# A mixer layer on eight cores: the attention's loads split, two blocks of state tables turned inside the attention, and the output weights loaded and split during the state space part

### What is the reference?

```python
def mixer_layer(x, p, seq_start, conv_buf, h0, s0_re, s0_im, k_past, v_past):
    hN = rms_norm(x, p['norm_g'])
    z = hN @ p['w_in']
    xa, ga, u, gb, q, k, v, gc = jnp.split(z, SPLITS, axis=-1)
    ...
    ya = ha.astype(x.dtype) * jax.nn.silu(ga)
    yb, s_re, s_im = s5_ssm(u, s0_re, s0_im, p['lam_re'], p['lam_im'], p['log_dt'],
                            p['b_re'], p['b_im'], p['c_re'], p['c_im'], p['d'])
    yb = jax.nn.gelu(yb)
    yb = yb * jax.nn.sigmoid(yb @ p['glu_w'].astype(jnp.float32) + p['glu_b'].astype(jnp.float32))
    yb = yb.astype(x.dtype) * jax.nn.silu(gb)
    ...
        outs = [dilated_attn_prompt(q, k, v, w, dl, slopes) for w, dl in DILATED]
    ...
    yc = combine_dilations(outs).reshape(n, t, D_ATT).astype(x.dtype) * jax.nn.silu(gc)
    og = p['out_g']
    y = jnp.concatenate([rms_norm(ya, og[:D_LRU]),
                         rms_norm(yb, og[D_LRU:D_LRU + D_SSM]),
                         rms_norm(yc, og[D_LRU + D_SSM:])], axis=-1)
    x = x + y @ p['w_out']
```

### What does the change do?

The far keys (`kT`) are loaded in three pieces in place of one: the nearest piece (`mid_loads`) at once, the two others when SyncE visits tiles 3 and 4; each bias table has a semaphore of its own, and GpSimd's first gather waits for the nearest piece alone. The cached keys are loaded at tiles 6 and 7. Of the far table GpSimd computes 12 of 16 groups, VectorE the last 4. Blocks 0 and 1 of the tables are transposed by TensorE in visits 12 and 13 of the attention, ahead of the weighing of tiles 10 and 11, and copied back by ScalarE. The store of the last tile's output is issued in `ssm`. Output weights 0 to 3 are loaded once the sample's scores have read the cached keys, 4 to 7 behind the gate's weights; ScalarE splits 0 to 3 during the state space part, 4 to 6 ahead of its `inverse(0)`, and 7 in the gate. In the gate ScalarE runs a one-element Sigmoid where it had waited for the weights and split 3 of them. VectorE's lows 1 and 2 move from the gate's end to the output stage.

```diff
-CACHE_LOADS = {3: CACHE_HALVES[0], 5: CACHE_HALVES[1]}
+CACHE_LOADS = {6: CACHE_HALVES[0], 7: CACHE_HALVES[1]}
+FAR_LOADS = {3: 0, 4: 1}
...
-HIGHS_AHEAD, LOWS_AHEAD = 5, 3
+WO_FIRST, HIGHS_IN_HISTORY, LOWS_AHEAD = 4, 7, 1
...
+TURNED_AHEAD = 2
+BY_POOL = 3
...
+def last_far_table(v, keep, hist, down_w, temp, tabled):
+
+    down_c, far = keep["tables"]["down_c"], tokens_down(hist["lags_z"])
+    gs = slice(BY_POOL * PICK // P, GROUPS)
+    v.tensor_tensor(far[:, gs], far_part(down_c[:, 0], "c", gs), far_part(down_w[:, 0], "b", gs), ALU.mult).then_inc(tabled, 1)
+    v.tensor_tensor(temp, far_part(down_c[:, 1], "c", gs), far_part(down_w[:, 1], "b", gs), ALU.mult).then_inc(tabled, 1)
+    v.wait_ge(tabled, 2)
+    v.tensor_tensor(far[:, gs], far[:, gs], temp, ALU.add).then_inc(tabled, 1)
...
-    for g in range(0, GROUPS, n):
+    for g in range(0, BY_POOL * n, n):
...
+MID = HALO - 4 * P
+
+
+def mid_loads(sp, t, early):
 
     near = HALO - P
-    kT, bias = early["kT"], early["bias"]
-    sp.dma_start(kT[:, :, 0:near], t["kT_all"][:, :, 0:near]).then_inc(early["far_loaded"], 16)
-    sp.dma_start(bias[:, 2], t["bias_p"][:, 2]).then_inc(early["far_loaded"], 16)
-    sp.dma_start(early["bias16"][:], t["bias16"]).then_inc(early["far_loaded"], 16)
+    sp.dma_start(early["kT"][:, :, MID:near], t["kT_all"][:, :, MID:near]).then_inc(early["mid_loaded"], 16)
+    sp.dma_start(early["bias"][:, 2], t["bias_p"][:, 2]).then_inc(early["bias2_loaded"], 16)
+
+
+def far_load(sp, t, early, half):
+
+    at = slice(half * MID // 2, (half + 1) * MID // 2)
+    sp.dma_start(early["kT"][:, :, at], t["kT_all"][:, :, at]).then_inc(early["far_loaded"], 16)
+    if half:
+        sp.dma_start(early["bias16"][:], t["bias16"]).then_inc(early["bias16_loaded"], 16)
...
             pool.wait_ge(near_loaded, 16)
-            pool.wait_ge(far_loaded, 48)
+            pool.wait_ge(mid_loaded, 16)
...
+            def turn_tables(b):
+
+                pe.wait_ge(scored, HEADS * len(TILES))
+                pe.wait_ge(tabled, 3 * (b + 2))
+                for x, of in enumerate(("table_h", "lags_z")):
+                    for n in range(PICK // P):
+                        at = (b * PICK // P + n) * P
+                        last = pe.transpose(s_ps[:, x, b * PICK + n * P:b * PICK + (n + 1) * P], hist[of][:, at:at + P], keep["ident"][:])
+                last.then_inc(tables_turned, 1)
+
             def visit(tile, back):
                 if back is not None:
                     turn(back)
+                if back is not None and back.u >= len(TILES) - TURNED_AHEAD:
+                    turn_tables(back.u - len(TILES) + TURNED_AHEAD)
                 if tile is not None:
                     score(tile)
                 if back is not None:
...
             for at in CACHE_HALVES:
                 sp.dma_start(late["cache"][:, 1, at], t["cache_v"][:, at]).then_inc(late["v_cached"], 16)
+            sp.wait_ge(sample.s_done, PAIRS)
+            for k in range(WO_FIRST):
+                load_w_out(k, late["wo_first_loaded"])
...
-            sample.stores(sp)
+            sp.wait_ge(sample.o_done, 1)
...
-            for k in range(KT):
-                sp.dma_start(late["cache"].rearrange("p j n -> p (j n)")[:, k * D:(k + 1) * D], t["w_out"][:, k]).then_inc(late["wo_loaded"], 16)
+            for k in range(WO_FIRST, KT):
+                load_w_out(k, late["wo_loaded"])
+            sample.stores(sp)
...
+            act.wait_ge(hist_done, HPAIRS)
+            act.wait_ge(late["wo_first_loaded"], 16 * WO_FIRST)
+            for k in range(WO_FIRST):
+                out_weight_high(act, late, k)
             sample.copy_out(act)
             act.wait_ge(dm_loaded, 16 * CH)
             act.activation(y_sq.rearrange("p c n -> p (c n)"), yaT.rearrange("p c n -> p (c n)"), ACT.Square).then_inc(ya_squared, 1)
             act.wait_ge(ya_set, 2)
+            act.wait_ge(late["wo_loaded"], 16 * (KT - WO_FIRST))
+            for k in range(WO_FIRST, HIGHS_IN_HISTORY):
+                out_weight_high(act, late, k)
...
                 if m == 0:
-                    act.wait_ge(late["wo_loaded"], 16 * KT)
-                    for k in range(HIGHS_AHEAD - 2):
-                        out_weight_high(act, late, k)
+                    act.activation(warm[0:rows], eps[0:rows], ACT.Sigmoid)
...
-            for k in range(HIGHS_AHEAD - 2, HIGHS_AHEAD):
+            for k in range(HIGHS_IN_HISTORY, KT):
                 out_weight_high(act, late, k)
...
             highs_ab(0)
-            for k in range(HIGHS_AHEAD, AB):
-                out_weight_high(act, late, k)
             highs_ab(1)
             weigh_levels(0, 0, 0)
             highs_ab(2)
-            for k in ATT_ROWS:
-                out_weight_high(act, late, k)
```

More of the change, by code:

```diff
@@ L1421, in out_weight_places @@
         return f.sb("wo_hi", [P, KT, D], F32R), f.sb("wo_lo", [P, KT, D], F32R)
-HIGHS_AHEAD, LOWS_AHEAD = 5, 3
+WO_FIRST, HIGHS_IN_HISTORY, LOWS_AHEAD = 4, 7, 1
+assert WO_FIRST * D <= CACHE and HIGHS_IN_HISTORY * D <= HT * D_SSM
 def out_weight_high(act, late, k):
@@ L1458, in table_of_tile_before, with far_part @@
         nc.gpsimd.tensor_tensor(out, a, b, op).then_inc(shifted, 1)
+TURNED_AHEAD = 2
+BY_POOL = 3
+def far_part(x, of, gs):
+    count = gs.stop - gs.start
+    if of == "c":
+        return x[:, gs].rearrange("p g (o c) -> p g o c", o=1).broadcast_to([P, count, TBL, CH])
+    return x[:, gs].rearrange("p g (b o) -> p g b o", o=1).broadcast_to([P, count, TBL, CH])
+def last_far_table(v, keep, hist, down_w, temp, tabled):
[5 more added lines that the diff above has]
+    v.tensor_tensor(far[:, gs], far[:, gs], temp, ALU.add).then_inc(tabled, 1)
 def history_tables(nc, pool, keep, hist, down_w, tabled):
@@ L1473, in history_tables @@
     temp = hist["turn_pick"][:].rearrange("p (g b c) -> p g b c", g=n, b=TBL)
[L1475 to L1479, removed]
+    part = far_part
     every = slice(0, GROUPS)
@@ L1520, in first_loads @@
     load_v(sp, t, early, TILES[1])
-def far_loads(sp, t, early):
+MID = HALO - 4 * P
+def mid_loads(sp, t, early):
     near = HALO - P
-    kT, bias = early["kT"], early["bias"]
-    sp.dma_start(kT[:, :, 0:near], t["kT_all"][:, :, 0:near]).then_inc(early["far_loaded"], 16)
-    sp.dma_start(bias[:, 2], t["bias_p"][:, 2]).then_inc(early["far_loaded"], 16)
-    sp.dma_start(early["bias16"][:], t["bias16"]).then_inc(early["far_loaded"], 16)
+    sp.dma_start(early["kT"][:, :, MID:near], t["kT_all"][:, :, MID:near]).then_inc(early["mid_loaded"], 16)
[5 more added lines that the diff above has]
+        sp.dma_start(early["bias16"][:], t["bias16"]).then_inc(early["bias16_loaded"], 16)
 def over(x, n):
@@ L1539, in power, with store_o @@
     return pw[:, x].rearrange("p n (g o) -> p g n o", o=1)[:, :, n:n + 1].broadcast_to([P, GROUPS, 1, GC])
+def store_o(sp, t, late, back):
+    s = back.u % UNROLL
+    for e in range(LANES if back.wide else 1):
+        rows = slice(e * Q16, (e + 1) * Q16) if back.wide else slice(0, P)
+        sp.dma_start(t["o_all"][back.level][back.rows(e), :], late["o"][rows, s]).then_inc(late["o_stored"][s], 16)
 def attend(nc, t, keep, late, early, hist):
@@ L1558, in attend @@
         o_ps = f.ps("o_ps", [P, 512])
-        near_loaded, far_loaded, first_loaded, bias0_loaded, bias1_loaded = (
-            early[n] for n in ("near_loaded", "far_loaded", "first_loaded", "bias0_loaded", "bias1_loaded"))
+        near_loaded, mid_loaded, far_loaded, first_loaded = (early[n] for n in ("near_loaded", "mid_loaded", "far_loaded", "first_loaded"))
+        bias0_loaded, bias1_loaded, bias2_loaded, bias16_loaded = (early[f"bias{n}_loaded"] for n in (0, 1, 2, 16))
         weighed, shifted, tabled = early["weighed"], f.sem("shifted"), f.sem("tabled")
+        last_tabled, tables_turned = f.sem("last_tabled"), f.sem("tables_turned")
         v_loaded = [early[f"v_loaded{j}"] for j in range(SLOTS)]
@@ L1583, in _ @@
             sp.dma_start(t["lru_s"], early["h_s"]).then_inc(keep["state_stored"], 16)
-            far_loads(sp, t, early)
+            mid_loads(sp, t, early)
             def visit(tile, back):
@@ L1597, in visit @@
                     load_v(sp, t, early, tile)
+                if tile is not None and tile.u in FAR_LOADS:
+                    far_load(sp, t, early, FAR_LOADS[tile.u])
                 if tile is not None and tile.u == len(TILES) - 2:
@@ L1604, in visit @@
                     sp.dma_start(late["cache"][:, 0, at], t["cache_kT"][:, at]).then_inc(late["k_cached"], 16)
-                if back is not None:
+                if back is not None and back.u < len(TILES) - 1:
                     sp.wait_ge(o_out, back.u + 1)
[L1607 to L1610, removed]
+                    store_o(sp, t, late, back)
             visits(visit)
@@ L1631, in _ @@
                 if tile.wide:
+                    pool.wait_ge(far_loaded, 32)
                     at = slice(tile.start, tile.start + LANES)
@@ L1735, in visit @@
```

(56 more changed lines are left out.)

### What does the profiler show before the change?

How to read it: one execution, slowest core, us unless ns; L and a number is a source line. 1 busy time by engine, 2 the same in 40 slices (tenths; PEclk the granted TensorE clock), 3 DMA queues, 4 the chain that set the end, 5 groups by cost and what they waited for, 6 DMA issues and landing times. The chain is left out here.

```text
span 857.3 us, 13651 instructions; the slowest of 8 cores (846.6 to 857.3 us)
## 1 busy us (share of the span) xinstructions
PE 782.0 (91%) x5037; PEld 651.7 (76%) x5037; DVE 514.6 (60%) x1078; ACT 453.4 (53%) x886; POOL 281.1 (33%) x461
## 2 busy tenths in 40 slices
PE   4979899999999999999999899997799798984997
PEld 4879888888888888888888588756686585662783
DVE  4569788464655736647457492256365189457764
ACT  5878888274472653744625571546365134076431
POOL 0022333600388888840000000007569596000000
PEclk9989999999999999999999999997699699996999
DMA  8575443303314134042025270019748740470432
GB/s 249 192 223 179 148 148 111 114 17 138 110 38 148 45 104 132 16 148 85 25 68 160 86 150 18 16 32 258 235 149 255 205 127 7 58 224 8 139 107 107
DMA packets 50095, 102.50 MB, mean 120 GB/s; under 512 B 10586, under 2 KB 35890, under 8 KB 47066
## 3 DMA queue, kind: packets, MB, share of 16 engines
q1 hardware_dynamic: 50028, 101.63, 39.4%
HBM read 81.39 MB, written 19.62 MB: 118 GB/s over the span
## 5 line engine op out<-in xcount | busy, mean ns | idle before, releaser
L790 PE MATMUL tok_ps<-w_hi,x_hi 128*128 128x512 f32 (+2 forms) x512 | 198.4, 388 | 0.0
L791 PE MATMUL tok_ps<-w_lo,x_hi 128*128 128x512 f32 (+2 forms) x512 | 192.7, 376 | 0.0
L792 PE MATMUL tok_ps<-w_hi,x_lo 128*128 128x512 f32 (+2 forms) x512 | 191.7, 374 | 0.0
L765 PE MATMUL ch_ps<-x_hi,w_hi 128*128 128x256 f32 (+1 forms) x432 | 130.1, 301 | 11.5 <-DVE w_lo L1048 11.4
L766 PE MATMUL ch_ps<-x_lo,w_hi 128*128 128x256 f32 (+1 forms) x432 | 122.8, 284 | 0.0
L767 PE MATMUL ch_ps<-x_hi,w_lo 128*128 128x256 f32 (+1 forms) x432 | 122.7, 284 | 0.0
L942 ACT ACTIVATE z<-tok_ps,rs 128x1024 f32<-128x1024 f32 (+2 forms) x38 | 34.0, 907 | 162.4 <-PE tok_ps L792 137.2
L792 PEld LDWEIGHTS tok_ps<-w_hi,x_lo 128*128 128x128 f32 (+1 forms) x512 | 94.3, 184 | 21.6
L791 PEld LDWEIGHTS tok_ps<-w_lo,x_hi 128*128 128x128 f32 (+1 forms) x512 | 94.5, 185 | 20.4
L790 PEld LDWEIGHTS tok_ps<-w_hi,x_hi 128*128 128x128 f32 (+1 forms) x512 | 94.2, 184 | 20.6
L1096 DVE SCALAR_TENSOR_TENSOR xc<-yaT_xa,few,xc 128x256 f32<-128x256 f32 x144 | 83.2, 581 | 29.4 <-ACT xc L911 24.6
(11 more groups left out here) (385 smaller groups left out, 1620.3 us busy)
## 6 DMA issues: line engine op xcount, KB each, us to landing
x_tok<-in_x_tok SPq DMA_DIRECT2D x32, 512.0 KB, 8.5
x_raw<-in_xT SPq DMA_DIRECT2D x15, 1024.0 KB, 6.7
w_ring<-in_w_hist SPq DMA_DIRECT2D x11, 384.0 KB, 4.3
s_cache<-in_w_out SPq DMA_DIRECT2D x8, 512.0 KB, 9.5
mid_v_all<-z SPq DMA_DIRECT2D x20, 192.0 KB, 2.5
mid_kT_all<-kT_stage SPq DMA_DIRECT2D x20, 192.0 KB, 5.8
v_tiles<-mid_v_all SPq DMA_DIRECT2D x20, 192.0 KB, 7.5
mid_u_hist<-z SPq DMA_DIRECT2D x28, 128.0 KB, 2.1
```

Source lines behind the costliest of these rows:

```text
L765: pe.matmul(out, w_hi[:, k, cols], xh[:, k, 0:n], start=(k == 0), stop=False)
L790: pe.matmul(out, xh, w_hi[:, k, c0:c1], start=(k == 0), stop=False)
L791: pe.matmul(out, xh, w_lo[:, k, c0:c1], start=False, stop=False)
L792: last = pe.matmul(out, xl, w_hi[:, k, c0:c1], start=False, stop=(k == KT - 1))
```

### What were the times without the change?

| what | value |
|---|---|
| time, median of 3 | 862.95 us |
| profiled execution | 859.09 us, span 857.3 us on its slowest core (846.6 to 857.3 over the cores) |
| TensorE busy | 782.0 us (91%) |
| VectorE, ScalarE, GpSimd busy | 514.6, 453.4, 281.1 us |
| 580 to 600 us (attention, level 0) | TensorE 16.24 of 20 us, clock 0.74, DMA share 1.00, 252 GB/s |
| 600 to 620 us (into level 1) | TensorE 13.69, clock 0.65, DMA share 0.74 |
| 660 to 680 us (end of attention) | TensorE 12.74, clock 0.77 |
| 700 to 720 us (state space part) | VectorE 19.59, DMA share 0.00 |
| 740 to 760 us (its end) | TensorE 20.00, ScalarE 7.98, 206 GB/s |
| 760 to 780, 780 to 800 us (gate, start of the output) | TensorE 12.85 and 11.21, clock 0.83 and 0.57 |

### What did the forecast say?

Stages run one behind another, each judged by its last wait, TensorE pacing attention: -6.3 - 5 + 1 + 2 - 2 + 5 - 6 - 1.5 = -12.8 us, so about 849 us; 8 in 10 between 840 and 858 us.

### Faster or slower?

Run time went down by 0.66%.

The changed kernel takes 854.83 us (median of 5 runs, 853.85 to 856.68) against 860.8 us of the kernel before in the same measurement: ratio 0.9934, 95% interval 0.991 to 0.9958. It is faster by some 6 us, under half of the 12.8 us that were forecast; the time lies inside the range that was given, 840 to 858 us. Medians are over all runs, ratios and intervals over the fast ones alone (in some executions of any kernel the cores of one die have a lower clock and take longer), so a ratio need not be the quotient of two medians.

The account below looks back on a forecast made before the run.

Parts of the forecast that it names:

- The wait at level 1 goes, -6.3 us: Attention, step to level 1: TensorE's 6.31 us idle for GpSimd's gather goes once the near piece is waited for alone: -6.3 us.
- The slow work behind it goes, -5 us: Attention behind that wait: four groups at the lower clock, together about 6 us over full clock, mostly go: -5 us.
- values compete with the far keys, +1 us: Attention: the far pieces, now loaded later, compete with the values of tiles 4 and 5: +1 us.
- the transposes at the tail, +2 us: Attention's tail: 16 transposes and their wait for GpSimd's table stand ahead of weighing tiles 10 and 11: +2 us.
- The state space part starts 2 us nearer, not 4.4 us: State space start: loses two table blocks, 4.4 us of TensorE; VectorE and u's gathering wait elsewhere: -2 us, earlier barrier included.
- ScalarE waits for weights 4 to 7 ahead of the logarithm, +5 us: State space end: ScalarE waits for weights landing about 753 us, plus three 1 us splits, before `inverse(0)`: +5 us.
- The gate, -6 us and -1.5 us at its end: Gate: ScalarE's 3.05 us wait, 2.95 us splits, most of a table load go: -6 us; one split, two lows fewer: -1.5 us.
- The output stage, 0: Output stage: stays bound by TensorE, no change in time.

### Why was the prediction half right?

Forecast were 12.8 us less, "about 849 us" (862.95 us less 12.8 is 850.2 us, so that number stood a microsecond too low); measured were 6.0 us less, 854.8 us, and a ratio of 0.9908 in place of 0.9934 in a second measurement. Two steps failed. The gate was to give 6 us up to its Sigmoid and gave 2.3 us (3.0 us up to the first, 0.7 us lost up to the last), and the far keys loaded late were to cost the attention 1 us and cost some 3 us. That the time fell inside the range is no proof of the sum. The main cause of the measured outcome is that the split loads remove the wait for all far keys at the attention's level 1: with the attention's loads alone put back (far keys in one piece, cached keys early) the kernel took 860.45 us, a ratio of 0.9973 to the kernel before, TensorE waited 6.14 us for GpSimd's gather again, and the attention grew by 7.4 us in the mean of the cores.

Point by point:

- **The wait at level 1 goes, -6.3 us.** Right: from the attention's start to its first score on gathered keys the cores need 6.5 us less (26.3 to 19.8 us, mean of 8).
- **The slow work behind it goes, -5 us; values compete with the far keys, +1 us; the transposes at the tail, +2 us.** Together -2 us were forecast for the rest of the attention and +0.3 us came (65.0 to 65.3 us). The slow work did go: the weighing behind the first gathered score takes 2.89 us, not 5.38 us, and from VectorE's scoring of tile 4 to that of tile 5 it is 5.6 us in place of 9.3 us once the stores are issued ahead of the far keys: -3.7 us, so the 5 us were too many. The tail was sized well: with no tables turned in the attention the stretch from level 1 to its end is 1.8 us shorter (1.0 to 2.4 us over four executions to compare with). The step that failed is the +1 us, in size and in mechanism. With the change TensorE waits for no values at tiles 4 to 8, and 0.9 us for them once later (1.2 us in the second execution), behind the cached keys. What waits are the stores of finished tiles: they are issued right behind the pieces of far keys (1.15 MB each) and of cached keys (1.25 MB each), and VectorE needs their slot four tiles later. VectorE's wait for them rose from 1.8 to 8.0 us; with the stores issued first it was 2.4 us, and tiles 4 to 8 took 22.4 us, where the change takes 25.2 to 25.4 us: some 3 us, not 1. These sizes add up to +1 us, and +0.3 us was measured; the rest stays open.
- **The state space part starts 2 us nearer, not 4.4 us.** Right in its ground: VectorE and ScalarE wait for u, and ScalarE's copies had filled just that wait. On one core it waits 3.00 us for u with two table blocks turned ahead, and not at all with none, and the part takes as long either way. The 1.8 us that came at the start are the shorter border (3.1 to 1.3 us from the attention's last copy to the first transpose of a table), which stays with all tables turned behind it. The likely ground is the store of the last tile: on the slowest core of the profile before SyncE issued it by 678.7 us, ahead of the barrier and of the first transpose at 680.04 us, and on that of the profile after from 679.59 us on, behind the first transpose at 676.67 us; no run put it back alone. As the tables cost about 2 us in the attention, that part of the change alone is a loss of about 2 us.
- **ScalarE waits for weights 4 to 7 ahead of the logarithm, +5 us.** Right: +5.0 us (13.3 to 18.3 us). Three splits are 2.95 us of it. The other 2 us are the wait: TensorE's product for the logarithm ends 11.9 us behind the square's start on every core in both profiles, the last weights land 14.0 us behind it in the mean (12.6 to 16.0 us). With wait and splits moved into the gate, and nothing else, the stretch is 13.7 us and the kernel took 852.0 us, beside 856.71 us for the change.
- **The gate, -6 us and -1.5 us at its end.** The largest miss. From the last Gelu to the first output matmul came -4.4 us (27.7 to 23.3 us): -3.0 us to the first Sigmoid on data, +0.7 us to the last one, -2.1 us behind. The 6 us were ScalarE's wait for weights (3.05 us), its three splits (2.95 us) and most of a table load (1.28 us) as the slowest core showed them, nearly in full and as if ScalarE were alone. That failed twice. The wait of one core was not that of all: from the last Gelu to the first Sigmoid on data the slowest core needed 8.9 us, the eight cores 5.7 to 10.6 us and 7.4 us in the mean; with the three splits in the gate and the weights landed it is 5.8 us, so the mean wait was 1.6 us. And the Sigmoid also needs VectorE's sum of TensorE's product: in the profile before that product ended at 767.1 us, VectorE's 0.69 us for the sum could have followed, and the Sigmoid began at 771.4 us, so at most 3.6 us were to be had on that core. In the profile after ScalarE is ready early and waits 2.39 us for that sum, and 1.3 us in the mean of the cores.
- **The output stage, 0.** Right: 64.9 and 65.0 us.

The two stretches that missed, the rest of the attention and the gate, explain 2.3 us and 3.1 us (7.5 forecast, 4.4 measured), and the start of the state space part 0.7 us (2 forecast, 1.3 measured): 6.1 us, against 6.4 us between the forecast and the mean of the cores. The move of the output weights as a whole is worth nothing: put back alone, it gave 854.62 us and a mean span of 846.0 us against 846.6 us: the +5 us ahead of the logarithm and the -4.4 us in the gate cancel.

"DMA: Bandwidth & Descriptors" of the Trainium skill says, under "Queues, rings and completion order", that on each DMA engine descriptors are consumed in ring order. The trace agrees: turning the order of issue alone, at the same bytes, took 5.6 us off VectorE's waits for the stores, and the stores of tiles 1 and 2 landed 4.1 and 5.7 us after their issue in the mean of the cores, where behind the far keys they took 8.5 and 9.4 us.

### What carries over to other kernels?

A load that is put off until it is needed joins a queue that by then has other customers: look up which small stores and loads are issued behind it and who waits for them, and issue those first. When an engine's wait is taken away, the gain ends at the next input of the same instruction; read when each of the others was ready, and how long the wait is on the other cores, before counting it in full. A wait put in front of a chain (here logarithm, exponential, Gelu) costs what it lasts beyond the input that the chain waits for anyway (2 us here, of 11 to 15 us of idle time), and the work put behind it in full (2.95 us). The same work one stage later, where the data had landed, cost some 2 us of these 5.

### What was not expected?

Two of the three parts of this change brought nothing or cost time, though each took work off the place it was aimed at: 4.4 us of TensorE at the start of the state space part turned into waiting for u (3.00 us on one core), and the 8 transposes in each of two visits lengthened the attention by about 2 us. The output weights' move gained in the gate what it cost ahead of the logarithm.

The cached keys, moved to tiles 6 and 7, make trouble of the same kind. On core 0 VectorE waits three times, and the longest of the three waits, 4.64 us, is for a store issued 0.5 us behind 1.25 MB of cached keys (630.38 and 630.86 us); the other two, 3.50 and 3.31 us, are for stores issued right behind far keys (604.45 and 610.87 us). The store issued at 618.49 us, with no load over 0.2 MB since 610.87 us, landed 5.1 us later and nobody waited for it.

The time follows the slowest of eight cores, and which one that is changes from execution to execution: with the change the slowest core lay 8.3 us above the mean (854.9 and 846.6 us) in the first profile and 4.6 us (855.1 and 850.5 us) in the second. A gain of 6 us is read from the stretches of all cores, not from one core of each.
